# Both sample layers in the second half, and convolution items at the head of the first block of a hybrid decoder

**Profiler page.** One profiled execution on the slowest core, in us unless ns is written; L12 is line 12 of the kernel. 1 busy time (PEld: TensorE's weight loads), 2 busy tenths in 40 slices (PEclk: granted clock), 3 DMA queues, 4 the chain that ended last, 5 costly groups with the idle time before them and its releaser, 6 DMA issues.

```text
span 2061.4 us, 35177 instructions; the slowest of 8 cores (2048.3 to 2061.4 us)
## 1 busy us (share of the span) xinstructions
PE 1924.8 (93%) x11767; PEld 951.9 (46%) x11976; DVE 1009.8 (49%) x1861; ACT 607.8 (29%) x1268; POOL 385.4 (19%) x900
## 2 busy tenths in 40 slices
PE   4669999899999999999998999999999999989997
PEld 2335454444455444444444444444445545444443
DVE  2425565533355665633355665633355656553335
ACT  3424222211135412311136412311136422221112
POOL 1202223111121122311110122311111222321100
PEclk9879999999999999999999999999999999989999
DMA  9296888544457443554554643564463577864432
GB/s 180 56 171 107 135 136 145 107 73 72 92 82 135 73 82 54 90 85 80 87 129 109 158 82 55 77 99 82 72 102 62 104 133 129 157 97 72 72 52 87
DMA packets 111485, 204.70 MB, mean 99 GB/s; under 512 B 17104, under 2 KB 26064, under 8 KB 111056
## 3 DMA queue, kind: packets, MB, share of 16 engines
q0 software_dynamic: 85248, 169.91, 50.6%
q1 hardware_dynamic: 26064, 32.54, 5.5%
HBM read 358.50 MB, written 15.21 MB: 181 GB/s over the span
## 4 chain that ended last, share of the span: by engine, by line
PE 84%; DMA 5%; DVE 4%; issue 3%; ACT 2%; POOL 1%; DVEq 0%; SPq 0%; ACTq 0%; POOLq 0%
PE bank L619 56%; PE bank L610 26%; DMA wring<-w_in 2%; DMA wring<-w_kv 1%; DMA scr<-st_p 1%; PE bank L649 1%; DMA xT<-x_p 1%; DVE xT L926 1%; POOL wring L1105 1%; DVE scr L1011 1%; PE bank L738 1%; DVE hT L926 0%; DVE scr L1000 0%; DVE scr L1014 0%; DVE scr L973 0%
## 5 line engine op out<-in xcount | busy, mean ns | idle before, releaser
L619 PE MATMUL bank<-hT,wring 128*128 128x512 bf16 (+1 forms) x6892 | 1323.4, 345 | 33.1 <-DMA wring<-w_in 15.2
L619 PEld LDWEIGHTS bank<-hT,wring 128*128 128x128 bf16 x7040 | 598.6, 99 | 687.6 <-issue 54.7
L1105 POOL DMA_DIRECT2D wring<-w_in x352 | 187.8, 548 | 780.3 <-PE bank L610 547.4
L888 ACT ACTIVATE scr<-bank 128x512 f32<-128x512 f32 (+1 forms) x240 | 125.3, 522 | 550.4 <-PE bank L619 548.7
L1077 DVE TENSOR_TENSOR scr<-bank,scr 128x512 f32<-128x512 f32 (+1 forms) x160 | 95.6, 597 | 276.8 <-PE bank L610 276.8
L610 PE MATMUL bank<-aC,wring 128*128 128x512 bf16 (+2 forms) x757 | 143.9, 334 | 6.6 <-DMA wring<-w_kv 6.0
L1075 DVE TENSOR_TENSOR scr<-bank,scr 128x512 f32<-128x512 f32 (+1 forms) x80 | 47.7, 597 | 162.5 <-PE bank L610 154.9
L610 PE MATMUL bank<-aA,wring 128*128 128x512 bf16 (+1 forms) x630 | 126.6, 341 | 0.5
L610 PE MATMUL bank<-aP,wring 128*128 128x512 bf16 (+1 forms) x624 | 125.8, 341 | 0.8
L610 PE MATMUL bank<-mgR,wring 128*128 128x512 bf16 (+1 forms) x628 | 115.6, 341 | 1.1 <-DVE xT L1088 0.5
L961 DVE TENSOR_TENSOR scr<-bank,scr 128x512 f32<-128x512 f32 (+1 forms) x80 | 47.6, 596 | 117.5 <-PE bank L619 117.5
(11 more groups left out here) (125 smaller groups left out, 1594.7 us busy)
## 6 DMA issues: line engine op xcount, KB each, us to landing
wring<-w_in POOLq DMA_DIRECT2D x352, 256.0 KB, 5.7
mgR<-ck POOLq DMA_DIRECT2D x32, 512.0 KB, 8.3
mgR<-cv POOLq DMA_DIRECT2D x32, 512.0 KB, 8.2
xT<-x_p SPq DMA_DIRECT2D x8, 1024.0 KB, 14.4
wring<-w_kv POOLq DMA_DIRECT2D x32, 256.0 KB, 9.8
wring<-w_bc POOLq DMA_DIRECT2D x32, 256.0 KB, 4.9
wring<-w_bp POOLq DMA_DIRECT2D x32, 256.0 KB, 5.4
wring<-w_ba POOLq DMA_DIRECT2D x32, 256.0 KB, 5.4
```

The source lines that it names most:

```text
L619: ins_ = pe.matmul(out, wgt(block_no, kc), hT[:, kc, t.col:t.col + t.n], start=(kc == 0), stop=(kc == KC - 1))
L888: a.activation(out=sg[:, 0:n], in_=bk(st, 0)[:, 0:n], func=AF.Sigmoid).then_inc(mine, 1)
L1105: g.dma_start(out=wring[:, issued % RING, 0:src.shape[1]], in_=src).then_inc(dsem["W%d" % (issued % RING)], 16)
```

**Timings so far.**

- time before, median of 3 runs: 2167.05 us (2063.13 to 2213.94)
- time of the profiled execution: 2063.16 us
- span of its slowest core: 2061.4 us (cores 2048.3 to 2061.4)
- TensorE busy: 1924.8 us (93%), 11767 matmuls
- VectorE, ScalarE, GpSimd busy: 49%, 29%, 19%
- DMA: 204.70 MB, mean 99 GB/s
- the chain that ended last: TensorE 84%, DMA 5%, VectorE 4%

**Task.**

```python
def layer(x, mem_k, mem_v, conv_prev, pool_prev, pos, ...):      # 2 layers, D_MODEL 1024
    h = rmsnorm(x, norm_g)
    z = h @ w_in                                                 # 1024 -> 11 * 1024
    hc, bc, cc, gc, hp, gp, q, ga, mc, mp, ma = jnp.split(z, idx, axis=-1)
    u_ext = jnp.concatenate([conv_prev, cc * hc], axis=1)
    y_conv = sum(conv_w[k] * u_ext[:, k:k + t] for k in range(3))
    conv_br = (bc * y_conv * jax.nn.silu(gc)) @ w_br_conv
    p_ext = jnp.concatenate([pool_prev, hp], axis=1)
    mixed = causal_multiscale_pool(p_ext, pos)                   # windows 2, 4, 8, 16; one per group
    pooled = jnp.einsum('btgc,gcd->btgd', mixed, pool_w) * pool_scale
    pool_br = (pooled * jax.nn.silu(gp)) @ w_br_pool
    p = jax.nn.softmax(q @ mem_k.T * 256 ** -0.5)                # 4 heads, 256 memory rows
    att_br = (p @ mem_v * jax.nn.silu(ga)) @ w_br_att
    merged = sigmoid(mc) * conv_br + sigmoid(mp) * pool_br + sigmoid(ma) * att_br
    return x + merged @ w_out, ...
# prompt: 8 x 2048 positions, mem_k/mem_v = rmsnorm(mem) @ w_kv, written out too
# sample: 128 x 4 positions, mem_k/mem_v read from a cache (per layer, sequence and head)
# last: rmsnorm of both outputs
```

**Patch.** The sample tile goes with blocks 2 and 3 (second half, layers 0 and 1) instead of blocks 0 and 3. Block 0 now begins with convolution items j = 0 to 2 of P0 and then of P1, and its convolution stage begins at j = 3. x of the first two tiles arrives in four pieces each, every piece with a semaphore of its own; the first weight block waits for the second piece. The memory is loaded and normed once, for both layers, after the six convolution items; the keys and values of both layers are made in block 0, one head before each head's queries. Attention items come in another order (P0 twice, P1, S0, P1, S0). The norm of P1 that is left to the next block is multiplied in two halves of four chunks, and so are the final norms of the first half. The copy of sample scores is a step of its own right after the last key piece, and a background piece "T" follows its "X" only after another prompt step. The output part of pooling (poolB) is run after the next prompt tile's input part, and sample tiles keep their gates and means in buffers of their own.

```diff
-BLOCKS = ((0, 0, True), (0, 1, False), (1, 0, False), (1, 1, True))
+BLOCKS = ((0, 0, False), (0, 1, False), (1, 0, True), (1, 1, True))
+FIRST = 3
...
-    def bg(k):
-        while background and k > 0:
-            background.pop(0)()
-            k -= 1
+    gap = [0]
+
+    def bg(t):
+
+        if t.kind == "P":
+            gap[0] += 1
+        if background and not (background[0][0] == "T" and gap[0] < 1):
+            what, piece = background.pop(0)
+            if what == "X":
+                gap[0] = 0
+            piece()
...
+            if which == "K" and qd == 3:
+                P.add("bgC", act=1, l=l, hh=hh)
...
         def softmax(hh):
-            P.add("bgX", act=1, pe=1, l=l, hh=hh)
+            P.add("bgX", pe=1, l=l, hh=hh)
...
+    first_w = [conv_w(0, j) for j in range(FIRST)]
+    for t in (P0, P1):
+        if t is P1:
+            nsq(P1, xin[512], "aA1", 4, 8)
+            nsum(P1, "aA1")
+            nmul(P1, 0, xin[512])
+        for j in range(FIRST):
+            st = conv_item(0, 0, j, t, first_w[j])
+            st.f["by_chunk"] = j == 0
+            if t is P0 and j == FIRST - 2:
+                nsq(P1, xin[512], "aA1", 0, 4)
+            if t is P1:
+                free(first_w[j], st)
+    mem_norm()
...
-        items = [(pair, t, hh) for pair in ((0, 1), (2, 3)) for t in tiles for hh in pair]
+        order = [(P0, 0), (P0, 1), (P1, 0)] + [(S0, 0)] * sample + [(P1, 1)] + [(S0, 1)] * sample
+        items = [(t, pair + h2) for pair in (0, 2) for t, h2 in order]
...
-                if hh == 2:
-                    if half == 0:
-                        kv_head(l, 2)
-                        kv_head(l, 3)
+                if bno == 0:
+                    kv_head(0, hh)
...
-                if bno == 0 and k == 2:
-                    sample_heads(l)
-                if n_ >= len(items) // 2:
-                    bg(1)
+                if bno == 0 and k % 2:
+                    kv_head(1, k // 2)
+                if n_ >= 4:
+                    bg(t)
...
+            if t.kind == "P":
+                P.take(a, "m", POOL_M[p])
+                no += 1
+                for b in behind:
+                    pool_B(b)
+                behind = []
+            behind.append(a)
+            bg(t)
...
+                    if bi < 2:
+                        bg(t)
+                    if behind and t is P1:
+                        for b in behind:
+                            pool_B(b)
+                        behind = []
                 free(w, st)
+                if bi == 1:
+                    while background:
+                        background.pop(0)[1]()
...
+                nmul(P1, nl, x1, False, 0, 4)
             late.append(first)
+            late.append(lambda nl=nl, x1=x_of[512]: nmul(P1, nl, x1, False, 4, 8))
...
-                    if issued == 4:
-                        w.wait_ge(dsem["x0"], of["xin"][0].f["done"])
+                    if issued == 0:
+                        w.wait_ge(dsem["open0_1"], 16)
+                    elif issued == 4 * FIRST:
+                        w.wait_ge(dsem["open512_3"], 16)
...
+                        if t is P1:
+                            w.wait_ge(*w_landed(4 * FIRST - 5))
+                        for q_ in range(4):
+                            q.dma_start(out=xT[:, 2 * q_:2 * q_ + 2, t.col:t.col + 512], ...)
                 elif k == "mem":
...
+                    w.wait_ge(dsem["open512_3"], 16)
```

More of the change, by code:

```diff
@@ L165, in sample_heads @@
             if order[v][1] == "V" and order[v][2] == 0:
[L166 to L171, removed]
+                background.append(("X", lambda hh=order[v][0]: softmax(hh)))
+                background.append(("T", lambda hh=order[v][0]: P.add("bgT", pe=1, act=1, l=l, hh=hh)))
@@ L173, in nsum, with nsq @@
+            background.append(("U", lambda v=v: unit(v)))
+    sq_parts, sum_of = {}, {}
+    def nsq(t, x_of, sq, lo=0, hi=KC):
+        st = P.add("nsq", act=hi - lo if t.kind == "P" else 1, t=t, x_of=x_of, sq=sq, lo=lo, hi=hi)
+        sq_parts[t.col] = (sq_parts[t.col] if lo else []) + [st]
     def nsum(t, sq):
-        st = P.add("nsum", banks=1, pe=1, act=2, t=t, sq=sq, of=P.by_kind["nsq"][-1])
+        st = P.add("nsum", banks=1, pe=1, act=2, t=t, sq=sq, parts=sq_parts[t.col])
+        sum_of[t.col] = st
@@ L183, in nmul, with store_y, mem_norm @@
         return st
[L185 to L189, removed]
+    def store_y(t, half, fins):
+        P.add("yst", t=t, half=half, fins=fins, done=P.dma_done("x%d" % t.col, 2))
+    def mem_norm():
+        P.add("kvn", banks=1, pe=1, act=4, dve=16)
     def kv_head(l, J):
+        sg = (J + 3 * l) % 4
+        staged = P.dma.get("kvst%d" % sg, 0)
@@ L199, in make_plan, with conv_item @@
+        P.add("kvs", l=l, J=J, sg=sg, done=P.dma_done("kvst%d" % sg, 3))
     late = []
-    xin = {}
[L203 to L206, removed]
+    def conv_item(l, half, j, t, w):
+        st = P.add("conv", banks=4, pe=4, act=2, dve=6, pool=2, l=l, half=half, j=j, t=t, w=w, by_chunk=False)
+        for name, slot in zip(("hc", "ue", "sg"), CONV_SLOTS[conv_no[0] % 4]):
+            P.take(st, name, slot)
+        P.let_go(st.buf["hc"], ("conv", "dve", st.end("dve")))
+        P.let_go(st.buf["ue"], ("conv", "dve", st.at["dve"] + 4), ("conv", "pool", st.end("pool")))
+        P.let_go(st.buf["sg"], ("conv", "dve", st.end("dve")))
+        conv_no[0] += 1
+        return st
@@ L207, in make_plan, with conv_w @@
+    conv_no = [0]
+    def conv_w(l, j):
+        return [blk(ins["w_in"][l, off // 128 + j]) for off in (OFF_HC, OFF_CC, OFF_GC, OFF_BC)]
+    xin = {}
+    for t in (P0, P1):
+        for q in range(4):
+            P.dma_done("open%d_%d" % (t.col, q))
+        xin[t.col] = P.add("xin", t=t, half=0, done=None)
+    P.add("mem", done=P.dma_done("mem"))
+    xin[1024] = P.add("xin", t=S0, half=0, done=P.dma_done("x1024"))
     nsq(P0, xin[0], "aA0")
@@ L209, in make_plan @@
     nmul(P0, 0, xin[0])
[L210 to L222, removed]
+    first_w = [conv_w(0, j) for j in range(FIRST)]
+    for t in (P0, P1):
+        if t is P1:
[10 more added lines that the diff above has]
+    mem_norm()
+    late = []
     for bno, (half, l, sample) in enumerate(BLOCKS):
@@ L256, in att_C @@
                 P.let_go(a.buf["g%d" % q], ("attC", "dve", d.at["dve"] + q + 1))
[L258 to L263, removed]
+        if sample:
             sample_heads(l)
         w_of = {}
-        for n_, (pair, t, hh) in enumerate(items):
+        for n_, (t, hh) in enumerate(items):
             if hh not in w_of:
-                if hh == 2:
-                    if half == 0:
-                        kv_head(l, 2)
-                        kv_head(l, 3)
-                for h2 in (pair if bno else (hh,)):
-                    w_of[h2] = [blk(win(off, 2 * h2 + q)) for off in (OFF_Q, OFF_GA) for q in range(2)]
+                if bno == 0:
+                    kv_head(0, hh)
+                w_of[hh] = [blk(win(off, 2 * hh + q)) for off in (OFF_Q, OFF_GA) for q in range(2)]
             if t.kind == "S":
@@ L312, in make_plan @@
             P.add("stc", l=l, done=P.dma_done("ucS"))
-        it = 0
-        for j in range(8):
-            w = [blk(win(off, j)) for off in (OFF_HC, OFF_CC, OFF_GC, OFF_BC)]
+        conv_no[0] = 0
+        for j in range(0 if bno else FIRST, 8):
+            w = conv_w(l, j)
             for t in tiles:
[L317 to L325, removed]
+                st = conv_item(l, half, j, t, w)
                 if after:
                     after.pop(0)()
-                bg(1)
+                bg(t)
             free(w, st)
@@ L334, in make_plan, with pool_B @@
             P.add("str", l=l, src="uH", after=("conv", "pool"), done=P.dma_done("state"))
[L337 to L360, removed]
+        items = [(g, t) for g in range(4) for t in ([P0, S0, P1] if sample else [P0, P1])]
+        behind, no = [], 0
+        def pool_B(a):
+            g, t, w = a.f["g"], a.f["t"], a.f["w"]
+            b = P.add("poolB", banks=2, pe=2, dve=2, l=l, g=g, t=t, w=w, a=a)
+            if t.kind == "P":
                 P.let_go(a.buf["m"], ("poolB", "pe", b.end("pe")))
@@ L363, in make_plan @@
                     P.let_go(a.buf["g%d" % q], ("poolB", "dve", b.at["dve"] + q + 1))
-                if last:
-                    free(a.f["w"], b)
-                bg(1)
+            else:
+                for q in range(2):
+                    P.let_go(a.buf["e%d" % q], ("poolA", "pool", a.end("pool")), ("poolB", "pe", b.end("pe")), ("poolB", "dve", b.end("dve")))
+            if t is P1:
+                free(w, b)
+        for g, t in items:
+            if t is P0:
+                w = [blk(win(off, 2 * g + q)) for off in (OFF_HP, OFF_GP) for q in range(2)] + [blk(ins["pool_w"][l, g])]
+            at0 = t.kind == "P" and half == 0 and t.col == 0
+            sums = (1 if at0 else 2) if t.kind == "P" and g >= 2 else g + 1
```

(81 more changed lines are left out.)

142 lines of the change are left out of this document (69 added, 73 removed).

**Estimate beforehand.** The prediction took TensorE to bound the kernel nearly everywhere, with time to win where it stands or runs at a reduced clock. It summed 2063 - 38 (opening) - 14 (later waits) to about 2011 us, range 1986 to 2038.

**After the run.** Change in run time: -1.0%.

| | before | after |
|---|---|---|
| time, median (lowest to highest), 4 runs each | 2115.11 us (2063.13 to 2213.94) | 2114.49 us (2041.58 to 2317.42) |
| ratio after to before | | 0.9899, 95% interval 0.9875 to 0.9922 |
| span of the profiled execution, slowest core | 2061.4 us | 2040.0 us (cores 2024.4 to 2040.0) |

Here and in the experiments, medians hold runs in which one half of the chip was slowed; the ratios leave those out. The change makes the kernel about 1.0% faster: about 21 us by the two profiled executions, where 52 us were forecast.

A forecast was written before the change was run, and what follows sets the result against it.

The forecast's parts named there:

- TensorE bounds the kernel, and the time to be won lies at the start: Whole kernel: TensorE bounds it nearly everywhere; of the first 150 us, 74 us are lost to standing or reduced clock.
- First projection at about 22 us, then about 4 us for the second tile's norm and 4 for the memory norm: Start of block 0: first projection at about 22 us instead of 31.77, then some 4 us of waiting for each norm.
- 35 to 38 us lost by 150 us: First 150 us: first projection's start, two norm waits and 5 to 8 us of leftovers, instead of 74 us lost.
- A gain of 38 us in the opening: First 150 us: leading convolution items, x in quarters, deferred memory norm and the moved sample tile gain about 38 us.
- its way to the other side: Slower outcome: background pieces hold up the weight ring, eight key/value heads starve block 0; about 2105 us, chance 0.04 (over 2% slower).
- 14 of 26 us of later waits regained: Later TensorE waits, 13.9 us for sample softmax and 11.9 us for pool sums: earlier copy and trailing pool outputs regain 14.
- The total of matrix work stays the same: Whole kernel: the change leaves the total of matrix work as it was, so no time is added or taken there.
- The rival: Cache loads in neighbouring blocks hold up the weight ring, first block starves as before: about 2105 us; over 2% slower, chance 0.04.

**Why the prediction was wrong.**

The change gained about 21 us where 52 were forecast. The main cause of the measured outcome: the change did free TensorE, and 47 us of what it could have brought (the last write of the median core, 2020.4 against 1973.8 us) were lost to three orderings that its new order of work exposed. The largest is at the start of the pool stage in both blocks with a sample tile. There the loads of the sample's pool state stood in SyncE's queue behind the state stores, 23.5 us after the first of them. The change had moved the sample tile from third to second place in its pool group, so TensorE now came to the sample tile's pool output after 16.6 us instead of 24.0, and stood there for means that VectorE could not make without the loads (11.8 us in block 2, 8.1 in block 3). Issuing two of the stores behind the loads took the last write of the median core from 2020.4 to 1992.9 us, and the ratio to the kernel before from 0.9899 to 0.9722. The same move in the kernel before the change did nothing that matters (ratio 0.9988). With two more repairs, told below (weight loads that held GpSimd's queue, and key/value heads that crowded one stage), the ratio is 0.9639.

Point by point:

- **TensorE bounds the kernel, and the time to be won lies at the start: right.** Before the change 74 us of the first 150 were lost to waits and a reduced granted clock on the slowest core, 70.5 on the median one.
- **First projection at about 22 us, then about 4 us for the second tile's norm and 4 for the memory norm: near.** Measured: 17.64 us, with a full stream from 21.46 us; 3.9 us; 5.9 us.
- **35 to 38 us lost by 150 us: 42.6 us measured on the slowest core, 43.5 on the median one.** The term missed is 7.24 us, in which TensorE stood from 39.9 to 47.1 us (5.7 to 7.7 by core). GpSimd issues the weight loads and also clears the two columns ahead of each convolution tile; its thirteenth load waited 24.5 us for x, and the clearing stood behind it. The granted clock then fell to 0.80 for the 20 us from 40. With these loads issued after the clearing, block 0's attention and convolution took 266.2 us instead of 276.6. The Trainium skill says the waiting part: "TensorE: Matmul & The Clock Gate", in the passage on engine queue depths, calls GpSimd's queue a strict first-in-first-out one, and "DMA: Bandwidth & Descriptors", in the anatomy of one DMA, says that a semaphore wait of a DMA is served by the issuing sequencer ahead of dispatch. The trace agrees with both for GpSimd: the load's wait took 24.53 us and the 0.16 us clearing came behind it. In SyncE's queue it looks the same: the pool loads left 0.44 us after the last store, which itself had waited 14.75 us.
- **A gain of 38 us in the opening: this is the step that failed.** About 22 us were gained by 230 us on the median core, and 17 on the slowest. 27 and 32 us of it stood at 150 us, which the prediction took for the end of the opening; from there to 230 us the changed kernel lost 7.1 us (17 on the slowest core) where the kernel before had lost 2 to 3. The reason is the demand for weights: the keys and values of both layers were asked for within one attention stage. With layer 1's share moved into the convolution stage behind it, block 0 up to its convolution's end fell from 276.6 to 263.3 us, and TensorE ran without a gap and at full clock from 100 to 230 us. The prediction named this starvation, but only as part of its way to the other side. With this and GpSimd's queue put right, together with the stores, the loss by 230 us is 31.4 us against 72.5 before the change: 41 us gained, so the 38 us were there to be had.
- **What shortened the opening was not mainly what the prediction said.** It gave the first credit to the leading convolution items. Without them, block 0's attention and convolution took 281.1 us against 276.6 with them and 309.1 before the change. Some 12 us of that shortening are work that only moved (the sample tile's 26 us out, 14 us of key/value heads in, both estimates). About 16 of the 20 us that were gained came without the leading items; the version without them differs from the kernel before mainly in that the sample tile, its cache loads and the weight blocks that it held had left the first half, though x in quarters and the new places of the heads are in it too. The leading items' share was small because GpSimd's held queue took much of their gain: against the version with that queue freed (266.2 us) they are worth 15 us.
- **14 of 26 us of later waits regained: 5.9 us, and this term failed too.** Its two waits, for the sample softmax and for the pool means, came to 25.8 us before and 19.9 after. The softmax part was better than forecast: 13.9 us, and 4.2 us of a wait beside it, vanished from the trace, and block 3's attention and convolution fell by 6.5 us. The pool part had the wrong sign, 11.9 us before and 19.9 after. The prediction put the whole of it down to VectorE's sums; it had not asked when their inputs arrive. With the stores moved, TensorE's wait for the means is gone, and pooling and merge with a sample tile fall to about 250 us, from 260.3 and 263.0 before the change. Which part of the new pool order brings that was not tried apart.
- **The total of matrix work stays the same: right, but its place had a price.** Block 1 lost four key/value heads of some 3.5 us each (48 products in 3.5 us, from the trace's rows of that step), 14 us, and became only 9.2 us shorter. Those heads had filled the start of the block: TensorE's waits there were 0.2 us before and are 4.2 us now (2.4 for the second tile's norm, 1.8 for the copy of the queries). That link is read from the trace and was not tried. Blocks 2 and 3, which had no such heads before either, have the same 4.2 us at their starts, where the wait for the queries had been 4.4 and 4.5 us.
- **The rival (cache pieces in two neighbouring blocks hold up the weight ring, and the opening starves as before, 2105 us): its first half fell, its second was true in kind.** Block 3 was 6.5 us shorter up to its convolution's end, and block 2 was 25.7 us longer with the sample tile in it, no more than the 26.3 us by which block 3 with its sample tile exceeds block 1 without. The starvation was real at 13 us, not 76. Nor does its sum come out: 2063 us less the 38 and 14 us, with the 38 given back twice, is 2087 us, and without the 14 it is 2101.

The changed kernel with its two state stores moved took 2011.05, 2012.48 and 2017.15 us in its three fastest runs, and 2011 were predicted. That is a coincidence of sizes and does not bear the sum out: this kernel still had the small gain in the opening, and made up for it in the pool stage, with more than the forecast took from there.

What is still open: the 7.1 us in which TensorE waits for the second tile's norm at three block starts, 5.9 us for the memory norm, what the sample tile's place in the pool group costs by itself, and why the cores differ by 16 us in block 0 of the changed kernel (269.7 to 285.8 us) but by under 4 once the weight demand is spread (261.6 to 265.0). That they share the supply of weights would fit, and wasn't tried apart.

**What to carry to other kernels.**

Before moving a piece of work earlier, list what each in-order queue (the compute engines' and those that issue DMAs) has ahead of that piece's inputs: loads that left 16.1 us late and were harmless behind three tiles' inputs became a 27 us loss when they left 23.5 us late behind two. A queue that both issues prefetches and does small compute should issue nothing that can wait long ahead of compute that others need. And a balance drawn at a fixed time flatters a change that moves demand past that time; draw it at the end of the stage in which the moved work is done, and over all cores: here the slowest one lost 17 us where the others lost 4 to 8.

**What the runs showed of the hardware that was not expected.**

Stores that wait for one another can hold a queue for long. The copy of pool state from memory to memory (o_pls from st_p, 704 KB) held the next issue for 14.75 us, from 1228.99 to 1243.74 us, while the DMA engines were full (share 1.06 from 1225 to 1240 us), and for 9.58 us in the last block of the kernel before. The next store, of 8 KB, took 1.4 us from issue to landing in the one and 5.7 us in the other, so its size alone did not set its time.

A stall cost more than its own length. Around the stall from 39.9 to 47.1 us in the changed kernel the granted clock was 0.76 in the 10 us from 40, and 0.84 in the 10 us from 50, when TensorE was at work again. With 7.24 us of standing removed the stage was 10.4 us shorter. In block 2 TensorE stood 11.83 us for the sample's means; the granted clock was 0.50 of full speed (1.2 GHz, the lower of its two levels) in the 10 us from 1240, and 0.82 in the 10 us from 1250, in which TensorE was busy throughout. With that wait removed the pool stage was 14.8 us shorter.
